# A hybrid decoder step on one core: the conv stage of the DeltaNet layer reordered, with one conv tap on GpSimd, and two orders changed around the next norm

### What is the reference?

```python
def gdn_mixer(h, conv_prev, S0, p, i):
    z = h @ p['gdn_w_in'][i]                       # 1024 -> 3072 qkv + 8 b + 8 a + 1024 gate
    qkv, b_in, a_in, zg = jnp.split(z, ...)
    xp = jnp.concatenate([conv_prev, qkv], axis=1)
    conv = xp[:, 0:L] * cw[0]
    for j in range(1, 4):
        conv = conv + xp[:, j:j + L] * cw[j]
    q, k, v = jnp.split(jax.nn.silu(conv), 3, axis=-1)
    q, k = l2_normalize(q), l2_normalize(k)
    beta = jax.nn.sigmoid(b_in)
    g = -jnp.exp(p['gdn_A_log'][i]) * jax.nn.softplus(a_in + p['gdn_dt_bias'][i])   # decay rows
    o, S = gated_delta_chunked(q, k, v, g, beta, S0)          # cumulative sums of g per chunk, S stored
    return (rms(o) * silu(zg)) @ p['gdn_w_out'][i], xp[:, L:], S

h = layer_norm(ALPHA * h + gdn_mixer(h, ...), ...)            # norm 4
```

### What does the change do?

The stage `qk` is written out in full instead of looping over units 4 to 11. The decay rows on VectorE move from before `qk` to behind its unit 1 (the second unit), and the eight `dgb` products from behind units 0 to 3 and 12 to 15 to behind units 4 to 11. The first of the four conv taps goes to GpSimd, in `qk` and in `v`; VectorE's three other taps wait for it. GpSimd sums the tiles for norm 4 before it stores the four state blocks, and no longer waits there for the stores to land; GpSimd and VectorE wait for them at the start of the last FFN instead.

```diff
--- before.py
+++ after.py
@@ -58,7 +58,7 @@
 
 
 SPLIT_FIRST = ("conv", "gate", "za", "zb")
-WRITTEN_OUT = ("za", "zb", "abo", "out", "down")
+WRITTEN_OUT = ("za", "zb", "abo", "conv", "out", "down")
 WARM = 16
 
 ZA_ORDER = [12, 13, 4, 5, 6, 7, 0, 1, 2, 3, 8, 9, 10, 11]
@@ -1489,12 +1489,12 @@
             sel = C("sel8").rearrange("p (h c) -> p h c", h=8)
 
             def decays(k):
-                if not isinstance(k, int):
+                if not 4 <= k < 12:
                     return
-                if k == 0:
+                if k == 4:
                     pe.wait_ge(sem("const_gd_in"), 16)
                     pe.wait_ge(sem("rows"), 2)
-                h = k % 8 if k < 8 else k - 8
+                h = k - 4
                 bank = start(("dgb", h))
                 fin(pe.matmul(bank[:, 0:T], sel[R32, h, :], rows_g, start=True, stop=True), ("dgb", h))
 
@@ -1744,6 +1744,10 @@
                 pe.wait_ge(sem(f"round_free{e}"), 4)
             stage("gdo", 6)
 
+        def conv_col(q, k):
+            at = PCOLS["conv"][0] + QKV * q
+            return par[:, at:at + QKV].rearrange("p (k o) -> p k o", o=1)[:, k, :]
+
         def gdn_scalar(act, env):
             link = env["link"]
 
@@ -1766,7 +1770,7 @@
 
             def conv_out(k, slot):
 
-                act.wait_ge(sem("conv"), k * 4 + 4)
+                act.wait_ge(sem("conv"), k * 3 + 3)
                 nc.scalar.activation(g_c[:, k, 0:SEQ], g_acc[:, slot, 0:SEQ], ACT.Silu)
                 nc.scalar.activation(g_c[:, k, SEQ:T].rearrange("p (b s) -> p b s", s=DS), acc_sample(slot),
                                      ACT.Silu).then_inc(sem("conv_out"), 1)
@@ -1786,7 +1790,9 @@
                 return consume
 
             def decays(k):
-                h = k if k < 8 else k - 8
+                if not 4 <= k < 12:
+                    return
+                h = k - 4
                 key = ("dgb", h)
                 act.wait_ge(*full(key))
                 copy(key, g_gb[:, h, :], jb(key, T))
@@ -1955,18 +1961,14 @@
             def conv(k0, behind):
                 def consume(i, j, u0, use):
                     k = i * 4 + (k0 + j)
-                    dve.wait_ge(bank_free[j], i + (use[j] + 1))
-                    wait_count(dve, sem("conv_out"), i * 4 + (k0 + j - 1))
-                    for q in range(4):
+                    dve.wait_ge(sem("tap0"), k + 1)
+                    for q in range(1, 4):
                         cw = conv_col(q, k)
                         src = g_raw[:, k, q:q + CONVW]
-                        if q == 0:
-                            ins = V.tensor_scalar(g_acc[:, j % 2, :], src, cw, None, ALU.mult)
-                        else:
-                            dve.wait_ge(sem("conv"), k * 4 + q)
-                            ins = V.scalar_tensor_tensor(out=g_acc[:, j % 2, :], in0=src, scalar=cw,
-                                                         in1=g_acc[:, j % 2, :], op0=ALU.mult, op1=ALU.add)
-                        ins.then_inc(sem("conv"), 1)
+                        if q > 1:
+                            dve.wait_ge(sem("conv"), k * 3 + q - 1)
+                        V.scalar_tensor_tensor(out=g_acc[:, j % 2, :], in0=src, scalar=cw, in1=g_acc[:, j % 2, :],
+                                               op0=ALU.mult, op1=ALU.add).then_inc(sem("conv"), 1)
                     if behind:
                         behind(4 * i + j)
                 return consume
@@ -1979,30 +1981,30 @@
                         dst = g_l2[t // 8][:, (t % 8) * T:(t % 8 + 1) * T]
                         read(V.tensor_scalar(dst, jb(key, T), 1e-12, None, ALU.max), key)
 
-            def conv_col(q, k):
-                at = PCOLS["conv"][0] + QKV * q
-                return par[:, at:at + QKV].rearrange("p (k o) -> p k o", o=1)[:, k, :]
-
             env["stage"]("ba", none)
             dve.wait_ge(sem("conv_pad"), 1)
-            dve.wait_ge(sem("soft"), 1)
-            link(V.tensor_scalar(rows_g, rows_g, 0.0, None, ALU.max))
-            link(V.tensor_tensor(rows_g, rows_g, rows_e, ALU.add))
-            link(V.tensor_scalar(rows_g, rows_g, pc("alog", 0, R32), -1.0, ALU.mult, ALU.mult))
-            link(V.tensor_tensor_scan(out=rows_e, data0=C("scan", R32), data1=rows_g, initial=0.0,
-                                      op0=ALU.mult, op1=ALU.add))
-            link(V.tensor_copy(rows_g, rows_e))
-            for lo, hi, n in ((0, SEQ, CH), (SEQ, T, DS)):
-                a_ = rows_g[:, lo:hi].rearrange("p (c s) -> p c s", s=n)
-                o_ = rows_e[:, lo:hi].rearrange("p (c s) -> p c s", s=n)
-                V.tensor_tensor(o_, a_[:, :, n - 1:n].to_broadcast([HC, (hi - lo) // n, n]), a_,
-                                ALU.subtract).then_inc(sem("rows"), 1)
-            dve.wait_ge(sem("rows"), 2)
-            for n, src in enumerate((rows_b, rows_g, rows_e)):
-                rows = slice(0, HC) if n == 0 else R32
-                own = C("sel8", rows).rearrange("p (h c) -> p h c", h=HC)[:, :, 0:NS]
-                V.tensor_tensor(q_rows[n], bc(src[:, J2], 1, HC), own, ALU.mult).then_inc(sem("rows4"), 1)
-            env["stage"]("qk", conv(0, None))
+            def decay_rows(k):
+                if k != 1:
+                    return
+                dve.wait_ge(sem("soft"), 1)
+                link(V.tensor_scalar(rows_g, rows_g, 0.0, None, ALU.max))
+                link(V.tensor_tensor(rows_g, rows_g, rows_e, ALU.add))
+                link(V.tensor_scalar(rows_g, rows_g, pc("alog", 0, R32), -1.0, ALU.mult, ALU.mult))
+                link(V.tensor_tensor_scan(out=rows_e, data0=C("scan", R32), data1=rows_g, initial=0.0,
+                                          op0=ALU.mult, op1=ALU.add))
+                link(V.tensor_copy(rows_g, rows_e))
+                for lo, hi, n in ((0, SEQ, CH), (SEQ, T, DS)):
+                    a_ = rows_g[:, lo:hi].rearrange("p (c s) -> p c s", s=n)
+                    o_ = rows_e[:, lo:hi].rearrange("p (c s) -> p c s", s=n)
+                    V.tensor_tensor(o_, a_[:, :, n - 1:n].to_broadcast([HC, (hi - lo) // n, n]), a_,
+                                    ALU.subtract).then_inc(sem("rows"), 1)
+                dve.wait_ge(sem("rows"), 2)
+                for n, src in enumerate((rows_b, rows_g, rows_e)):
+                    rows = slice(0, HC) if n == 0 else R32
+                    own = C("sel8", rows).rearrange("p (h c) -> p h c", h=HC)[:, :, 0:NS]
+                    V.tensor_tensor(q_rows[n], bc(src[:, J2], 1, HC), own, ALU.mult).then_inc(sem("rows4"), 1)
+
+            env["stage"]("qk", conv(0, decay_rows))
             for key, n0, n in ((("gtokb", 0), 0, 1), (("gtok", 0), 1, 2)):
                 dve.wait_ge(*full(key))
                 read(V.tensor_copy(g_tok[:, n0:n0 + n], jb(key, 16 * n).rearrange("p (n h c) -> p n h c", n=n, h=4)),
@@ -2219,6 +2221,15 @@
             pool.wait_ge(sem("conv_in"), 16)
             G.tensor_copy(g_raw[:, :, 3 + SEQ:PADW].rearrange("p k (b s) -> p k b s", s=7)[:, :, :, 0:3],
                           g_cin).then_inc(sem("conv_pad"), 1)
+            for k in range(QKV):
+                use, kk = (TABLE["qk"][3], k) if k < 16 else (TABLE["v"][3], k - 16)
+                pool.wait_ge(bank_free[kk % 4], use[kk % 4] + kk // 4 + 1)
+                if k == 0:
+                    pool.wait_ge(sem("conv_pad"), 1)
+                if k > 1:
+                    pool.wait_ge(sem("conv_out"), k - 1)
+                G.tensor_scalar(g_acc[:, k % 2, :], g_raw[:, k, 0:CONVW], conv_col(0, k), None, ALU.mult
+                                ).then_inc(sem("tap0"), 1)
             pool.wait_ge(sem("conv_rows"), 1)
             pool.dma_start(a["conv_out"], g_cout).then_inc(sem("conv_stored"), 16)
 
@@ -2312,11 +2323,6 @@
                 pool.dma_start(a["gdn_p"][:, e::2, :], g_s[1][:, e]).then_inc(sem("gdn_p_stored"), 16)
             pool.wait_ge(sem("gdn_s_stored0"), 64)
             low_parts(pool, G, 6, 1, lambda d: g_c[:, 16 + d, :])
-            for h in range(4):
-                for y in range(2):
-                    pool.wait_ge(*out(("dsS", 1, y, h)))
-                pool.dma_start(a["gdn_s"][:, 4 + h], g_s0[4 + h]).then_inc(sem("gdn_s_stored1"), 16)
-            pool.wait_ge(sem("gdn_s_stored1"), 64)
 
         block = ctx.enter_context(nc.Block())
         phases = PHASES
@@ -2909,6 +2915,8 @@
                     if n == 0:
                         stage("up0", gated(n))
                     else:
+                        if n == 3:
+                            dve.wait_ge(sem("gdn_s_stored1"), 64)
                         late_stage(f"up{n}", n - 1)
                     stage(f"down{n}", residual(2.0 * ALPHA, "down", n - 1 if n else None,
                                                  {v: k for k, v in EARLY.items()}[n]))
@@ -3004,11 +3012,19 @@
             for ph in phases:
                 kind, n = ph[:-1], int(ph[-1])
                 if kind == "ffn":
+                    if n == 3:
```

(7 more changed lines are left out.)

### What does the profiler show before the change?

The page is one execution under the profiler, slowest core; times in us unless marked ns, Lnnn a source line. Parts: engine busy times, 40 slices in busy tenths (PEclk is TensorE's granted clock), DMA queues, the critical chain, the costliest instruction groups (busy, mean ns, idle before and its releaser), DMA issues.

```text
span 1532.6 us, 30649 instructions
## 1 busy us (share of the span) xinstructions
PE 1426.7 (93%) x12028; PEld 1346.5 (88%) x12028; DVE 919.1 (60%) x1235; ACT 632.6 (41%) x951; POOL 447.1 (29%) x455
## 2 busy tenths in 40 slices
PE   7999999877998799999999999989996889999996
PEld 7999999766698589999999999979986758999996
DVE  4444456975363365555567775568778556555554
ACT  4333336522142344333444443365473444433333
POOL 3333132442130222114311116320016552111243
PEclk9999999999698799999999999999999999999998
DMA  7555442300052055455445555424434015454541
GB/s 285 165 164 183 160 139 98 99 2 30 32 190 86 21 179 153 163 163 182 162 125 165 162 169 178 138 76 137 122 109 151 31 69 165 133 164 159 186 163 50
DMA packets 50621, 203.37 MB, mean 133 GB/s; under 512 B 5696, under 2 KB 5696, under 8 KB 49760
## 3 DMA queue, kind: packets, MB, share of 16 engines
q1 hardware_dynamic: 46224, 181.03, 36.3%
q0 software_dynamic: 4016, 19.81, 3.5%
q10 hardware_dynamic: 288, 1.18, 0.2%
HBM read 192.17 MB, written 9.83 MB: 132 GB/s over the span
## 4 chain that ended last, share of the span: by engine, by line
PE 79%; DVE 11%; issue 4%; ACT 4%; POOL 1%; DMA 0%; DVEq 0%; ACTq 0%; POOLq 0%
PE gemm L2434 21%; PE gemm L2438 21%; PE gemm L2435 21%; DVE wlo L2386 2%; ACT whi L2381 2%; PE gemm L2461 2%; PE job L707 1%; POOL xsum L2965 1%; DVE M L1967 1%; PE job L739 1%; PE job L1629 1%; PE job L831 0%; PE job L1582 0%; DVE M L2138 0%; PE gemm L513 0%
## 5 line engine op out<-in xcount | busy, mean ns | idle before, releaser
L2434 PE MATMUL gemm<-xhi,whi 128*128 128x290 f32 (+1 forms) x2040 | 621.3, 305 | 24.9 <-DVE wlo L2386 20.1
L2386 DVE TENSOR_TENSOR wlo<-raw,whi 128x1024 fp32r<-128x1024 f32 (+1 forms) x319 | 434.2, 1361 | 309.3 <-ACT whi L2381 307.0
L2381 ACT ACTIVATE whi<-raw 128x1024 fp32r<-128x1024 f32 (+1 forms) x319 | 358.5, 1124 | 621.7 <-PE gemm L2438 618.4
L2438 PE MATMUL gemm<-xlo,whi 128*128 128x290 f32 (+1 forms) x2040 | 611.1, 300 | 4.0 <-DVE xlo L400 4.0
L2435 PE MATMUL gemm<-xhi,wlo 128*128 128x290 f32 (+1 forms) x2040 | 608.6, 298 | 0.0
L2434 PEld LDWEIGHTS gemm<-xhi,whi 128*128 128x128 f32 x2040 | 390.4, 191 | 41.2 <-DVE wlo L2386 22.5
L2438 PEld LDWEIGHTS gemm<-xlo,whi 128*128 128x128 f32 x2040 | 389.4, 191 | 5.3 <-DVE xlo L400 4.7
L2435 PEld LDWEIGHTS gemm<-xhi,wlo 128*128 128x128 f32 x2040 | 390.4, 191 | 2.1
L2434 PE MATMUL gemm<-hhi,whi 128*128 128x288 f32 x704 | 209.6, 298 | 2.6 <-POOL hlo L2981 1.8
L2435 PE MATMUL gemm<-hhi,wlo 128*128 128x288 f32 x704 | 209.6, 298 | 0.0
L2438 PE MATMUL gemm<-hlo,whi 128*128 128x288 f32 x704 | 209.2, 297 | 0.0
(11 more groups left out here) (434 smaller groups left out, 1517.7 us busy)
## 6 DMA issues: line engine op xcount, KB each, us to landing
raw<-in_w_dram SPq DMA_DIRECT2D x255, 512.0 KB, 3.5
raw<-in_w_dram SPq DMA_DIRECT2D x64, 704.0 KB, 4.0
M<-in_ret_in_dram POOLq DMA_DIRECT2D x1, 2048.0 KB, 8.7
out_ret_s_dram<-M POOLq DMA_DIRECT2D x1, 2048.0 KB, 8.0
s_space<-in_gdn_in_dram POOLq DMA_DIRECT2D x4, 512.0 KB, 5.2
M<-in_gdn_in_dram POOLq DMA_DIRECT2D x4, 512.0 KB, 5.6
out_gdn_s_dram<-s_space POOLq DMA_DIRECT2D x4, 512.0 KB, 4.2
out_gdn_s_dram<-M POOLq DMA_DIRECT2D x4, 512.0 KB, 3.7
```

The lines of the kernel that those rows point to most:

```text
L2381: nc.scalar.activation(whi[c % SPL][:, 0:w], raw[c % RAW][:, 0:w], ACT.Copy).then_inc(hi_ready, 1)
L2386: nc.vector.tensor_tensor(wlo[c % SPL][:, 0:w], raw[c % RAW][:, 0:w], whi[c % SPL][:, 0:w].bitcast(F32), ALU.subtract).then_inc(lo_ready, 1)
L2434: pe.matmul(bank[:, 0:w_], whi[s][:, w], hi[:, f0 + q, 0:w_], start=first, stop=False)
L2438: mm = pe.matmul(bank[:, 0:w_], whi[s][:, w], lo[:, f0 + q, 0:w_], start=False, stop=last)
```

### How fast was the old version?

| what | value |
| --- | --- |
| time, median of 3 | 1535.76 us (1533.84 to 1537.7) |
| profiled execution, its own time | 1534.44 us |
| span of that execution | 1532.6 us |
| TensorE matmul busy | 1426.7 us (93%) |
| VectorE busy | 919.1 us (60%) |
| ScalarE busy | 632.6 us (41%) |
| GpSimd busy | 447.1 us (29%) |
| mean granted clock of TensorE | 0.966 |

### What was predicted before the run?

TensorE was taken to bound the step, idling where other engines cannot feed it. Gains of 5.5 (rows), 1.5 (conv) and 3.3 us (norm 4) sum to 10.3 us, so 1525.5 us, within 1519 to 1532 us.

### Faster or slower?

Change in run time: -0.55%.

The kernel after takes 1526.99 us (median of 6 runs, 1525.32 to 1530.12) against 1534.8 us for the kernel before in the same session: 7.8 us less, a ratio of 0.9945 with a 95% interval of 0.9921 to 0.9970 (4.6 to 12.1 us). The profiled execution has a span of 1524.6 us, 8.0 us less than the one before.

The account below looks back on a forecast made before the run.

Parts of the forecast that it names:

- the norm: Norm 4, behind the last projection: with tiles summed before the stores, TensorE's 3.6 us wait shrinks by 3.3 us.
- conv term: Conv in `qk` and `v`: one tap less on VectorE, about 0.38 us a unit, leaves TensorE the limit; 1.5 us in `v`.
- strongest way to the other side: Conv taps: GpSimd's tap 1.5 us late in 24 units adds 24 us, about 1549 us; slower given 0.04.
- term of the rows: Start of `qk`: moving the decay rows shrinks TensorE's 4.9 us wait; with the clock 4 to 7 us gained, 5.5 taken.
- step before unit 4: In `qk`: the rows, about 4 us of VectorE, hold up `wlo` of unit 4, a stall of about 3.4 us.
- the clock: Start of `qk`: TensorE's low clock after the wait gives time back, counted within the stage's 5.5 us, without its own size.

### Why was the prediction right in its sum and wrong in two of its three terms?

The prediction was 1525.5 us, within 1519 to 1532 us; 1526.99 us was measured. The gain forecast was 10.3 us in three terms (5.5 us for the decay rows moved into `qk`, 1.5 us for the conv tap on GpSimd, 3.3 us for norm 4), the gain measured 7.8 us (4.6 to 12.1).

**The main cause of the outcome is the norm.** With only the new order behind the last projection (sum first, store after) the kernel was 5.1 us faster (2.2 to 8.1); with only the conv stage changed, as the change has it, 0.9 us (between 3.8 us faster and 2.2 us slower). The prediction said 3.3 us for the norm: TensorE's wait for the sum, gone, with the stores landing in time. The trace of that kernel shows 3.7 us gone in front of the mean and 0.55 us behind it, and no wait for the stores. The mechanism was right. The size came out somewhat larger, with 3.3 us inside its interval, and it also varies: in four profiled kernels with the old order GpSimd waited 3.2, 3.9, 5.7 and 6.0 us for the stores to land, and TensorE 2.1, 3.6, 5.2 and 5.2 us for the sum.

**The conv term (1.5 us in `v`) failed at the price of the tap.** The prediction reckoned that 0.38 us a unit taken off VectorE would leave TensorE as the limit; the sum held no price for the tap on GpSimd. There the tap took 1.72 us, VectorE waited for it 18.1 us in all, and `v` became slower: from its first to its last sum of squares 34.58 us instead of 32.42 us. With the tap put back on VectorE, and all else as after, this was 32.23 us, `qk` was 0.7 us shorter too, and the kernel took 1524.68 us. The times say the same of the conv part alone: 0.9 us of gain with the tap on GpSimd, 6.6 us (4.0 to 9.4) with it on VectorE. The prediction had the late tap as its strongest way to the other side, with 24 us in 24 units. The tap did come late, by 0.75 us on average at VectorE, but in the traces it cost about 3 us and not 24, because VectorE had time to spare: with all taps on it, it still idles 0.8 us a unit in the middle of `qk`, where the products now stand. Nor was there much to gain by relief. With the stage written out and nothing else changed, VectorE's pace fell from 3.61 to 3.18 us a unit with all four taps on it, since the 0.19 us of wait in front of each of three taps in the loop nearly went away. VectorE had set the pace in the loop by waits and not by work.

**The term of the rows (5.5 us) failed where the stall was to shrink.** The prediction put stalls of 1 and 3.4 us in the place of the 4.9 us. The trace has 1.13, 0.62 and 3.78 us, 5.5 us. The step before unit 4 was seen rightly: the rows hold VectorE for 4 us, and no split passes them. With the rows put back in front of `qk` there is one stall of 4.5 us, and the kernel took 1528.34 us, level with the kernel after. So moving the rows by itself was worth nothing that the times show.

Nor did the term follow from its own figures. A wait of 4.9 us that gives way to 1 and 3.4 us shrinks by 0.5 us; the other 5 us were left to the clock, and no row gave them a price. The trace after shows what came of it. From the start of `qk` to the start of its sixth unit it takes 24.42 us instead of 27.52 us, but three `dgb` products have left that stretch, at 0.87 us each (a unit takes 4.06 us with one and 3.19 us without). That leaves about 0.5 us. The clock did give something back: the unit that ran at the low clock took 6.63 us before (the second) and takes 5.37 us after (the fifth), both with a product. The waits, three instead of one and 0.6 us longer together, took most of that again. In all `qk` gained 2.0 us, and writing the stage out, with nothing else changed, gives 2.1 us there.

**What the sum owes to chance.** The conv part with all taps on VectorE gained 6.6 us (4.0 to 9.4), so about the 7 us that the first two terms promised were there to be had. In its trace they came another way than forecast: some 2.8 us in `qk`, and 3.4 us of clock between `qk` and `v`, where the granted clock from 1084 to 1098 us was 0.76 before and 1.00 in that kernel. The GpSimd tap of the change as made takes most of it back: 0.9 us of the 6.6 us are left by the times, and by the traces of the two kernels 3.2 us of 6.4 us in the two stages. The sum came near because one term was too small and two were too large: the norm alone gave 5.1 us instead of 3.3 us, the conv part as made 0.9 us instead of 7.0 us, and the range was wide enough for the rest.

**What stays open.** The conv part as made and the norm alone add up to 6.0 us, the change measured 7.8 us; the intervals allow both. In the two profiles 2.7 us of the difference lie between the last sum of squares and the last state products, whose code is the same, with the low clock in other places; seven other profiles do not have this gain. In all six profiles with a changed conv stage the clock of 1084 to 1098 us was higher than before, but which part lifts it is not settled: with writing out alone it was 0.88 instead of 0.76. The start of `qk` varies by 3.3 us between the eight profiled kernels, all of it ahead of the change. The three that leave the products and taps where they were start it at 1017.0 to 1017.6 us, the five others at 1018.7 to 1020.3 us. One profile each cannot tell whether that is scatter; if it is not, it eats into what the conv part gains.

### What carries over to other kernels?

Before work goes to another engine, look at what that engine's instruction of this kind took at its slowest, beside the busy partner (2.06 us here, where the median was 0.58 us), and at whether the engine to be relieved is slow by work or by waits: here unrolling took away the waits, and the tap did not have to move. The 4 us of decay rows in VectorE's queue stalled TensorE in both places where they were tried, by 5.5 us in three waits and by 4.5 us in one, because the splits stand behind them in the queue; whether cutting the rows up or moving them to an engine with room would help was not tried. A wait for stores to land belongs in front of the first instruction that reuses their memory, not in front of work that does not: that alone was worth 5.1 us.

### What did the runs show of the hardware?

The forecast's sum gave GpSimd's tap no price, and the warning was in the trace before. A GpSimd instruction of the same kind on 288 columns took 0.58 us at the median and 2.06 us at most (min, median, max in ns), and the eight of the 24 that took over 1.8 us all ran beside a split:

```profile
L2994 POOL TENSOR_SCALAR x<-x,par x24: 572/582/2055, 714.8 to 1465.7; 128x288 f32<-128x288 f32 x24
```

In the timeline after, one tap (VectorE and GpSimd):

```profile
1110.87 1.23 DVE L2392 TENSOR_TENSOR wlo<-raw,whi 128x1024 fp32r<-128x1024 f32 x1 [1.61 <-ACT whi L2387]
...
1113.06 1.12 DVE L1970 SCALAR_TENSOR_TENSOR M<-M,par 128x312 f32<-128x312 f32 x2 [0.97 <-POOL M L2231]
```

```profile
1111.30 1.73 POOL L2231 TENSOR_SCALAR M<-M,par 128x312 f32<-128x312 f32 x1 [4.91 <-ACT M L1783]
```

The tap starts while VectorE's split runs and ends 0.93 us after the split's end (1112.10 to 1113.03 us). So it goes in unit after unit: 16 of the 24 taps start inside a split, and each ends 0.93 or 0.94 us behind it. The other way round it looks different. One tap started 0.11 us ahead of a split:

```profile
1105.32 1.06 POOL L2231 TENSOR_SCALAR M<-M,par 128x312 f32<-128x312 f32 x1 [2.28 <-ACT M L1783]
1105.43 1.49 DVE L2392 TENSOR_TENSOR wlo<-raw,whi 128x1024 fp32r<-128x1024 f32 x1
```

The tap took 1.06 us, and the split 1.49 us instead of 1.23 us: it ended 0.5 us behind the tap and lost 0.26 us, far less than the tap's length. The Trainium skill, "SBUF — State Buffer", section "SBUF: two separate sides", describes the port pair that the two engines share as an exclusive lock, held for the whole instruction, also between a VectorE operation with two SBUF inputs and a GpSimd operation that reads SBUF. The split has two SBUF inputs (`raw`, `whi`). The trace agrees with it for the taps that start inside a split, by the 0.93 us of work left at the split's end; it does not for this tap that started first, as the split was not held up for the whole of it. No run here changed the split's operands to take the lock away, so that the lock is what holds the taps up is argued and not shown.
